# The memory heads of layer 1 moved into the projection steps of their own tile, on two banks, with the next tile's norm ahead of them

**Profile.** One profiled execution on the slowest core, in us unless ns is written; L12 is line 12 of the kernel. 1 busy time (PEld: TensorE's weight loads), 2 busy tenths in 40 slices (PEclk: granted clock), 3 DMA queues, 4 the chain that ended last, 5 costly groups with the idle time before them and its releaser, 6 DMA issues.

```text
span 2247.9 us, 41951 instructions; the slowest of 8 cores (2228.8 to 2247.9 us)
## 1 busy us (share of the span) xinstructions
PE 1898.9 (84%) x13772; PEld 975.8 (43%) x13772; DVE 1027.0 (46%) x2136; ACT 731.0 (33%) x1502; POOL 402.2 (18%) x456
## 2 busy tenths in 40 slices
PE   4769879999999996777777677777778999999997
PEld 2424434444444443333433344444444444444444
DVE  2546544534525454555444454443335445254256
ACT  2545455011010014333456444454465210100102
POOL 1122310000000000233322243343431000000000
PEclk9889999999999996887888869988999999999999
DMA  9563362130324023677755586777675312213004
GB/s 192 126 118 48 57 86 37 21 57 9 48 38 66 1 40 65 122 130 134 115 77 77 77 138 104 109 106 110 102 114 76 57 19 39 39 19 57 10 1 160
DMA packets 130550, 168.74 MB, mean 75 GB/s; under 512 B 12219, under 2 KB 73915, under 8 KB 130346
## 3 DMA queue, kind: packets, MB, share of 16 engines
q0 software_dynamic: 115616, 134.46, 40.8%
q1 hardware_dynamic: 14730, 31.61, 4.0%
HBM read 278.90 MB, written 20.51 MB: 133 GB/s over the span
## 4 chain that ended last, share of the span: by engine, by line
PE 70%; issue 9%; DVE 7%; ACT 7%; DMA 4%; another core or an unknown queue 1%; DVEq 0%; POOL 0%; ACTq 0%; SPq 0%; POOLq 0%
PE bank L739 29%; PE bank L756 15%; PE bank L541 9%; PE bank L844 3%; PE bank L972 2%; ACT PT L1485 2%; ACT sq L1070 2%; PE bank L500 2%; PE bank L786 2%; PE bank L986 2%; PE bank L821 1%; DVE Xb L1946 1%; PE bank L799 1%; DMA p_wout<-w_out 1%; DVE KTg L1867 1%
## 5 line engine op out<-in xcount | busy, mean ns | idle before, releaser
L739 PE MATMUL bank<-xn,wgu 128*128 128x512 bf16 (+1 forms) x3520 | 651.5, 347 | 2.1 <-DVE xn L1646 2.1
L739 PEld LDWEIGHTS bank<-xn,wgu 128*128 128x128 bf16 x3520 | 315.3, 98 | 335.3 <-issue 4.5
L1323 ACT ACTIVATE sg<-bank 128x512 f32<-128x512 f32 (+1 forms) x220 | 117.1, 533 | 788.3 <-PE bank L739 788.2
L1829 DVE TENSOR_TENSOR aT<-bank,sg 128x512 bf16<-128x512 f32 (+1 forms) x220 | 134.2, 611 | 472.1 <-PE bank L739 472.1
L756 PE MATMUL bank<-aT,wdn 128*128 128x512 bf16 (+1 forms) x1760 | 333.2, 347 | 3.9 <-DVE hT L1843 3.7
L1843 DVE TENSOR_TENSOR hT<-bank,hT 128x512 f32<-128x512 f32 (+1 forms) x480 | 278.6, 607 | 59.4 <-PE bank L756 58.9
L756 PEld LDWEIGHTS bank<-aT,wdn 128*128 128x128 bf16 x1760 | 155.9, 98 | 179.5 <-issue 21.3
L2358 POOL DMA_INDIRECT Vg<-cv,idx x128 | 121.5, 949 | 412.0 <-PE bank L824 269.2
L1485 ACT ACTIVATE PT<-bank,biasJ 128x512 bf16<-128x512 f32 (+1 forms) x320 | 178.3, 617 | 50.7 <-PE bank L972 31.6
L2308 POOL DMA_DIRECT2D wgu<-w_gu x44 | 38.9, 895 | 721.9 <-PE bank L739 622.0
L986 PE MATMUL bank<-Vp,PT 128*128 128x65 bf16 x1088 | 91.9, 203 | 78.8 <-DVE PT L2095 36.8
(11 more groups left out here) (239 smaller groups left out, 2036.1 us busy)
## 6 DMA issues: line engine op xcount, KB each, us to landing
wgu<-w_gu POOLq DMA_DIRECT2D x44, 512.0 KB, 7.9
wdn<-w_down POOLq DMA_DIRECT2D x10, 1024.0 KB, 13.6
stg<-xp SPq DMA_DIRECT2D x16, 512.0 KB, 7.6
y_p<-ystg SPq DMA_DIRECT2D x16, 512.0 KB, 4.0
m_w<-w_mkv POOLq DMA_DIRECT2D x4, 1024.0 KB, 19.8
p_mks<-cmk POOLq DMA_DIRECT2D x16, 256.0 KB, 4.2
p_mvs<-cmv POOLq DMA_DIRECT2D x16, 256.0 KB, 5.0
Kg<-cmk POOLq DMA_DIRECT2D x16, 256.0 KB
```

What stands on the lines that cost most here:

```text
L739: mm = e.matmul(u.t[:, 0:n], lhsT=ws[:, kk, what, jj * 128:(jj + 1) * 128], rhs=xn[i][:, kk, :], start=(kk == 0), stop=(kk == 7))
L1829: e.tensor_tensor(out=aT[i][:, 2 * jb + jj, :], in0=u.t[:, 0:n], in1=sg[(blk * 2 * NT + 2 * i + jj) % 2][:, 0:n], op=ALU.mult).then_inc(u. ...
```

**Starting point.**

| what | before |
|---|---|
| median of 3 runs, and their range | 2263.33 us (2254.19 to 2271.41) |
| the profiled execution: its time, the span of its slowest core | 2249.5 us, 2247.9 us |
| PE, ACT, DVE busy, share of the span | 84%, 33%, 46% |
| chain that ended last: PE, DVE, ACT, issue | 70%, 7%, 7%, 9% |
| start of the first projection of tiles 0, 1, 2, 3 | 1076.30, 1135.09, 1184.64, 1235.04 us |
| first score of the forgetting attention | 1286.73 us |
| end of the eighth step (last head sum's start) in tiles 0, 1, 2, 3 | 1115.24, 1166.90, 1217.00, 1265.13 us |

**Reference program.**

```python
def mem_attention(q, mk, mv):
    s = jnp.einsum('bqhd,bmhd->bhqm', q, mk).astype(jnp.float32) * (q.shape[-1] ** -0.5)
    p = jax.nn.softmax(s, axis=-1)
    return jnp.einsum('bhqm,bmhd->bqhd', p.astype(mv.dtype), mv)
...
        z = rmsnorm(h, g_mix[l]) @ w_in[l]
        z_tok, z_mem = z[..., :TOK_WIDTH], z[..., TOK_WIDTH:]
...
            q = rmsnorm(z_tok.reshape(B, S, FOX_HEADS, FOX_HEAD_DIM), g_fox_q[l - N_A])
            tok = fox_attention(q, k_all, v_all, f_q, f_all, q_pos, k_pos).reshape(B, S, TOK_WIDTH)
        qm = rmsnorm(z_mem.reshape(B, S, MEM_HEADS, MEM_HEAD_DIM), g_mem_q[l])
        mo = mem_attention(qm, mem_k[l], mem_v[l]).reshape(B, S, MEM_WIDTH)
```

**Change tried.** The projections get banks 0 and 1. Banks 2 and 3 are shared in turn by the head sums and by the memory heads' scores, denominators and values. Memory head h is done in step 4 + h of its own tile: its scores ahead of the slot, its values behind it, with one buffer `Pm`. The squares of the next tile are taken two to a step in steps 0 to 3 and summed in steps 1 to 4; the norm's factor goes into its own buffer `rsQ` in step 4. VectorE multiplies a memory head out one step later, behind the query head of that step; it writes `Xb[0]` as soon as the eighth projection is done, and the next tile's first projection follows it block by block, behind its slot.

```diff
@@ -247,7 +247,8 @@
 
     ar = region(STG, 36864)
     Q = [ar.alloc("Q%d" % i, [128, 8, 512], BF16) for i in range(4)]
-    Pm = [ar.alloc("Pm%d" % i, [128, 2, 512], BF16) for i in range(2)]
+    Pm = ar.alloc("Pm", [128, 2, 512], BF16)
+    rsQ = ar.alloc("rsQ", [128, 512], F32)
 
     ar = region(STG + 32768, 51200 - 32768)
     PT = [ar.alloc("PT%d" % i, [128, 512], BF16) for i in range(4)]
@@ -389,12 +390,11 @@
         rs_use(("kv", i), "x", XB[("kv", i)] + 8)
     rs_use(("mix1", 0), "x", XB[("mix1", 0)] + 8)
     for i in range(4):
-        for c in CO:
-            rs_use(("h", 1, i, c), "b", ("ip", 1, i, c))
-        if i < 3:
-            rs_use(("mix1", i + 1), "x", XB[("mix1", i + 1)] + 8)
-        for hh in range(4):
-            rs_use(("d", i, hh), "b", ("mN", 1, i, hh))
+        for m in range(9):
+            if m:
+                rs_use(("h", 1, i, CO[m - 1]), "b", ("ip", 1, i, CO[m - 1]))
+            if 4 <= m < 8:
+                rs_use(("d", i, m - 4), "b", ("mN", 1, i, m - 4))
     for i in range(NT):
         rs_use(("ffn1", i), "x", XB[("ffn1", i)] + 8)
 
@@ -912,50 +912,65 @@
             e.wait_ge(w.free, w.n + 1)
             e.matmul(u.t[:, 0:32].rearrange("p (j h) -> p j h", j=4), lhsT=cst[:, C_E127:C_E127 + 128], rhs=fcum[:, 3::4, :], start=True, stop=True).then_inc(u.full, 1)
 
+        RM = (2, 3)
+
         def queries():
             for i in range(4):
-                e.wait_ge(s_xn, XB[("mix1", i)] + 8)
+                if i == 0:
+                    e.wait_ge(s_xn, XB[("mix1", 0)] + 8)
                 for m, c in enumerate(CO):
-                    project(("ip", 1, i, c), 512, f_win, Xb[0], (0, 1, 2))
+                    if 1 <= m <= 4 and i < 3:
+                        for kk in (2 * m - 2, 2 * m - 1):
+                            norm_sum(("mix1", i + 1), 512, kk)
+                    if m == 0:
+                        slot(32 + 8 * i)
+                    query_project(i, m, c)
                     if m:
-                        head_sum("mix1", i, 512, CO[m - 1])
-                    if i < 3:
-                        norm_sum(("mix1", i + 1), 512, m)
+                        head_sum("mix1", i, 512, CO[m - 1], RM)
                     if i == 0 and m == 1:
                         log_forgets()
                     if i == 0 and m == 3:
                         log_forget_ends()
-                    slot(32 + 8 * i + m)
-                head_sum("mix1", i, 512, CO[7])
...
-                w = ps[("ip", 1, i, 4 + hd)]
+                    if m >= 4:
+                        mem_scores1(i, m - 4)
+                    if m:
+                        slot(32 + 8 * i + m)
+                    if m >= 4:
+                        mem_values1(i, m - 4)
+                head_sum("mix1", i, 512, CO[7], RM)
+
+        def query_project(i, m, c):
+
+            u = ps.take(("ip", 1, i, c), (0, 1))
+            if u.n:
+                e.wait_ge(u.free, u.n)
+            for kk in range(8):
+                if m == 0 and i:
+                    e.wait_ge(s_xn, XB[("mix1", i)] + kk + 1)
+                mm = e.matmul(u.t[:, :], lhsT=f_win[:, kk, c * 128:(c + 1) * 128], rhs=Xb[0][:, kk, :], start=(kk == 0), stop=(kk == 7))
+            mm.then_inc(u.full, 1)
+
+        def mem_scores1(i, hd):
+            w = ps[("ip", 1, i, 4 + hd)]
+            e.wait_ge(w.free, w.n + 1)
+            for mc in range(2):
+                u = ps.take(("ms", 1, i, hd, mc), RM)
+                if u.n:
+                    e.wait_ge(u.free, u.n)
+                e.matmul(u.t[:, :], lhsT=mkT[1][:, hd, mc * 128:(mc + 1) * 128], rhs=Q[i][:, 4 + hd, :], start=True, stop=True).then_inc(u.full, 1)
+
+        def mem_values1(i, hd):
+            for mc in range(2):
+                w = ps[("ms", 1, i, hd, mc)]
                 e.wait_ge(w.free, w.n + 1)
+            for what in range(2):
+                u = ps.take(("mD" if what == 0 else "mN", 1, i, hd), RM)
+                if u.n:
+                    e.wait_ge(u.free, u.n)
                 for mc in range(2):
-                    u = ps.take(("ms", 1, i, hd, mc), RM)
-                    if u.n:
...
-                    mm.then_inc(u.full, 1)
+                    mm = e.matmul(u.t[:, :], lhsT=ones_b if what == 0 else mvb[1][:, mc, hd * 128:(hd + 1) * 128],
+                                  rhs=Pm[:, mc, :], start=(mc == 0), stop=(mc == 1))
+                mm.then_inc(u.full, 1)
 
 
         SR, AR = (0, 1, 2), (3, 4)
@@ -1425,8 +1440,9 @@
         def queries():
             for i in range(4):
                 for m, c in enumerate(CO):
-                    if i < 3:
-                        square(hT[i + 1][:, m, :], 512)
+                    if m < 4 and i < 3:
+                        for kk in (2 * m, 2 * m + 1):
+                            square(hT[i + 1][:, kk, :], 512)
                     head_square(1, i, 512, c)
                     if m:
                         head_rs(1, i, 512, CO[m - 1])
@@ -1438,36 +1454,37 @@
                         u = ps[("lfe", 0)]
                         e.wait_ge(u.full, u.nf + 1)
                         e.copy(out=fend[:, :, :].rearrange("p g h -> p (g h)"), in_=u.t[:, 0:32]).then_inc(u.free, 1)
+                    if i == 0 and m == 4:
+                        for p in range(2):
+                            e.wait_ge(d_ko[p], 16 * (9 - p))
+                            e.wait_ge(d_vo[p], 16 * (9 - p))
+                    if m >= 4:
+                        mem_probs1(i, m - 4)
                     slot(32 + 8 * i + m)
+                    if m >= 4:
+                        mem_den1(i, m - 4)
+                    if m == 4 and i < 3:
+                        if i:
+                            e.wait_ge(s_xn, XB[("mix1", i)] + 8)
+                        rstd(("mix1", i + 1), 512, float(D), rsQ, s_rsX)
                 head_rs(1, i, 512, CO[7])
-                if i < 3:
-                    norm_rs("mix1", i + 1)
...
-                u = ps[("mD", 1, i, hd)]
+
+        def mem_probs1(i, hd):
+            if i or hd:
+                w = ps[("mN", 1, i if hd else i - 1, (hd - 1) % 4)]
+                e.wait_ge(w.full, w.nf + 1)
+            for mc in range(2):
+                u = ps[("ms", 1, i, hd, mc)]
                 e.wait_ge(u.full, u.nf + 1)
-                e.activation(out=r[:, :], in_=u.t[:, :], func=AF.Ln).then_inc(u.free, 1)
-                e.wait_ge(u.free, u.n + 1)
-                e.activation(out=r[:, :], in_=r[:, :], func=AF.Exp, scale=-1.0).then_inc(s_rs, 1)
+                e.activation(out=Pm[:, mc, :], in_=u.t[:, :], func=AF.Exp, scale=RSQ128).then_inc(u.free, 1)
+
+        def mem_den1(i, hd):
+            r = rs_turn(("d", i, hd))
+            u = ps[("mD", 1, i, hd)]
+            e.wait_ge(u.full, u.nf + 1)
+            e.activation(out=r[:, :], in_=u.t[:, :], func=AF.Ln).then_inc(u.free, 1)
+            e.wait_ge(u.free, u.n + 1)
+            e.activation(out=r[:, :], in_=r[:, :], func=AF.Exp, scale=-1.0).then_inc(s_rs, 1)
 
         def attention():
             for x in range(NBLK):
@@ -2055,18 +2072,18 @@
                 for m, c in enumerate(CO):
                     if m:
                         query_head(i, 512, CO[m - 1])
+                    if m >= 5:
+                        memory(i, m - 5)
                     slot(32 + 8 * i + m)
-                query_head(i, 512, CO[7])
                 w = ps[("ip", 1, i, 3)]
                 e.wait_ge(w.full, w.nf + 1)
-                for part in range(2):
-                    if i < 3:
...
-                    memory(i, hd)
+                if i < 3:
+                    e.wait_ge(s_rsX, NT + i + 1)
+                    for kk in range(8):
+                        e.scalar_tensor_tensor(out=Xb[0][:, kk, :], in0=hT[i + 1][:, kk, :], scalar=vcol(V_GMIX + 8 + kk), in1=rsQ[:, :],
+                                               op0=ALU.mult, op1=ALU.mult).then_inc(s_xn, 1)
+                query_head(i, 512, CO[7])
+                memory(i, 3)
 
         def memory(i, hd):
             r = RSQ[("d", i, hd)]
```

More of the change, by code:

```diff
@@ L937, in keys @@
                 e.wait_ge(w.free, w.n + 1)
+            for what in range(2):
+                u = ps.take(("mD" if what == 0 else "mN", 1, i, hd), RM)
+                if u.n:
+                    e.wait_ge(u.free, u.n)
                 for mc in range(2):
-                    u = ps.take(("ms", 1, i, hd, mc), RM)
-                    if u.n:
-                        e.wait_ge(u.free, u.n)
-                    e.matmul(u.t[:, :], lhsT=mkT[1][:, hd, mc * 128:(mc + 1) * 128], rhs=Q[i][:, 4 + hd, :], start=True, stop=True).then_inc(u.full, 1)
@@ L1440, in queries @@
                         e.copy(out=fend[:, :, :].rearrange("p g h -> p (g h)"), in_=u.t[:, 0:32]).then_inc(u.free, 1)
-                    slot(32 + 8 * i + m)
-                head_rs(1, i, 512, CO[7])
-                if i < 3:
-                    norm_rs("mix1", i + 1)
[L1445 to L1465, removed]
```

(5 more changed lines are left out.)

**Estimate beforehand.** It took the stage to be bound by chains between engines, not TensorE's work; 24 us added a tile against tails of 18 to 21 us gave 10 to 20 us slower, taken as 12: 2275 us, range 2248 to 2298.

**After the run.** Change in run time: +2.3%.

With the change the kernel took 2313.84 us (median of 4 runs, 2308.84 to 2322.28) against 2261.89 us before (4 runs): a ratio of 1.0231, 95% interval 1.018 to 1.0282. In all medians of this part, executions in which the cores of a die showed a lower granted clock than the rest are left out.

A forecast was written before the change was run, and what follows sets the result against it.

The forecast's parts named there:

- The three links that the prediction chained: Steps 2 to 7: product behind query head, head's square behind next step's norm sum, projection on two banks behind query head.
- it forecast 5.4 us: Steps 5 to 7: projection, square, factor, query head and product, with the hand-overs, take 5.4 us before a head's first score.
- so 7.7 us a step: Steps 5 to 7: 5.4 us of chain plus some 2.3 for scores, exponentials and values; 11 us more in a tile.
- about 6 us a step instead of 4, and nearly 9 in step 4: Steps 2 to 4: waits for a norm sum and the query head, plus step 4's head; 9 us more in a tile.
- The row with the tail of the kernel before, at a clock of 0.76: Tail of tile 0 before: TensorE busy 8.67 of 19.5 us at clock 0.76; four such tails, together about 76 us, are removed.
- I take 12, since longer steps also hide waits that the slots have now: Whole kernel: 12 us slower taken from the 10 to 20 us sum, as longer steps hide waits of the slots.
- The prediction's own sum, 10 to 20 us: Whole kernel: added waits in the steps against the removed tails make it 10 to 20 us slower.
- its 24 us a tile: Each tile: 11 us in steps 5 to 7, 9 in steps 2 to 4, 4 for input, against a tail of 18 to 21.
- the next tile's input: In front of a tile's first projection: twice 2.74 us, formerly under the tail, now exposed; costs 4 us.
- The last factor and product of the last tile: End of the last tile: nothing is normed there, but these two stay exposed; no separate size given.
- The rival: Banks come free sooner, a head costs its step only 2 us: 76 us of tails become about 45, about 2232 us; faster by over 1%: 0.10.

**Why the prediction was right in its waits and wrong in their cost.**

The prediction was 2275 us, with a range to 2298 us; the kernel took 2313.84 us against 2261.89 us before. It forecast 12 us of loss and 52 us came, as much as the stage of the change grew: 206.2 us before, 258.5 us after, mean of the cores.

**The main cause.** Two waits that the new order of the lists and the shared buffers made, and the TensorE clock that they cost. In steps 5 to 7 a memory head's scores wait for a bank that VectorE frees behind the query head: 12 waits, 41.4 us. In steps 2 to 4 the projection waits for a query head: 11 waits, 27.6 us. Nine of them, 24.2 us, are 2.7 us long, because a head's square waits for a norm sum of the next step, for want of a buffer, and with two banks the projection waits for what follows; the other two stand in the last tile, which has no such sum. The granted clock of the stage fell from 0.87 to 0.77, and nearly the same instructions kept TensorE busy for 177.2 us instead of 154.4. With the product alone put ahead of the query head the kernel took 2282.12 us, with two more buffers of squares alone 2282.86 us, and with both 2245.99 us, 0.6% faster than before. So with both waits mended the move of the heads and the norm makes the stage 13 us shorter than before (193.4 us against 206.2), and the order and the buffers of the change cost it 65 us.

**Right: what waits for what.** The three links that the prediction chained were there: the product behind the query head, the square behind a norm sum of the next step, and with two banks the projection behind the query head. From a step's projection to the end of the product it forecast 5.4 us; the scores started 5.5 to 6.4 us behind the projection's start. That the norm's move by itself shows no cost, which the prediction did not price apart, was shown by a run of it alone (ratio 0.9993, 0.9953 to 1.0032).

**Wrong: what the steps take.** The failed step is the price of a step: "so 7.7 us a step" for steps 5 to 7, and "about 6 us a step instead of 4, and nearly 9 in step 4" for steps 2 to 4. Both were summed from durations at the higher level of the clock, with 1.89 us for a projection. On the slowest core of the changed kernel steps 5 to 7 took 28.4 to 30.9 us in a tile (the last one to the end of its values) instead of 23.1, 26 us too much in four tiles; steps 2 to 4 of the three tiles with a norm, from norm sum to norm sum, took 24.7 to 27.8 us instead of 21, 15 us too much. That is 41 us, and the prediction lacked 39. Most of it is a term that was left out, the clock. Filling the waits of steps 5 to 7 with idle matmuls, which changes no wait's cause, brought these steps to 24.5 to 25.1 us in a tile, which is 19 of the 26 us, and the stage from 258.5 to 240.9 us. The other 7 us, some 0.6 us a step, were missing from the sum at the higher level too. In steps 2 to 4 the seven projections of 3.2 to 3.6 us are 11 of the 15 us.

The row with the tail of the kernel before, at a clock of 0.76, stood in the prediction itself: it was read as a cost that would go away with the tail, and not as what any wait of some 3 us between short bursts of matmuls may do here. The Trainium skill, "TensorE: Matmul & The Clock Gate", section "HAM oscillation — how this bites in real kernels", tells of a loop whose matmuls start at half rate again after each wait for data. This trace agrees in the main: the two scores right behind the twelve waits took 1.01 us in seven cases and 0.59 us in five, and the pair of matmuls after the slot 1.01 to 1.06 us in all twelve, against 0.59 us for both in every step where the waits were filled.

**Right in kind, but small: "I take 12, since longer steps also hide waits that the slots have now".** The waits of the slots' matmuls, 6.0 us before, are gone. Every tile came out longer by 12 to 14 us all the same. The prediction's own sum, 10 to 20 us, is loosely drawn: its 24 us a tile against the tails of the first three tiles make 16 us, and what it sets against the tail of the last tile (21.6 us) is not written out.

**Wrong, to the other side: the next tile's input.** It was priced at 4 us in front of the first projection of each tile. VectorE writes it as soon as the eighth projection is done, under the rest of that step and the next slot, and the first projections waited 0.9 us for it in all. The last factor and product of the last tile cost little: the first attention score waited 7.7 us, against 6.6 before.

**The rival.** The faster ending, near 2232 us if a head costs its step only 2 us, did not come in the changed kernel. With both waits mended its condition nearly holds, a head's step of 5.9 to 6.1 us against the 4 us of a step before, and the time is 2245.99 us, 14 us above that ending.

**What to carry to other kernels.**

When work moves into the steps of a loop, write down for each engine's list what stands ahead of the instruction that frees a bank or a buffer: an operand that has long been ready helps nothing behind one that is not, and one swap of two lines was worth 32 us here. Count the buffers that two chains share through one semaphore's count, for a chain may come to wait for the other's next step. Price a step that will hold waits with durations read at the clock that such waits leave, or forecast at both levels.

**What the runs showed of the hardware that was not expected.**

Idle matmuls made the changed kernel faster, though not as fast as the kernel before: 144 of them, some 0.23 us each, in waits that stayed, raised the granted clock of the stage from 0.77 to 0.91 and shortened it by 18 us of 258.5. Short waits were enough to keep the clock low, though not each time: behind waits of 2.7 us, with a projection and the slot's small matmuls between them, projections of steps 2 to 4 took 3.2 to 3.6 us in seven cases of nine, most of it at the lower of the two levels (1.2 GHz); with the product put ahead alone, which leaves these waits, it was eight of nine. In the last tile of the changed kernel even waits of 1.7 us stood before projections of 3.3 and 3.6 us, but with the product put ahead both took 1.89 us behind the same waits. With waits of 1.0 to 1.3 us at the same place (four buffers of squares, tiles 1 and 2) all took 1.89 us.
